# Two recurrences of a decoder step: the finished output rows go through the scalar engine and Pool, not through the vector engine

## The chip, the cores and the metric

The kernel runs on one core of a Trainium2 chip. The metric is the device time of one execution in microseconds (us), lower is better; three executions of the kernel before give a median of 2104.81 us (2101.04 to 2106.07). A core has five engines that run their own instruction streams side by side and wait for each other by semaphores: TensorE (PE, matmuls; its weight loads are shown as PEld), VectorE (DVE), ScalarE (ACT), GpSimd (POOL) and SyncE (SP, which here issues the DMAs). Matmul results land in PSUM; everything else works from SBUF.

## The reference

Two layers run over 1040 prompt tokens and 8 sample sequences of 4 tokens (1072 rows of 1024 features). Layer one has four mLSTM heads and an RG-LRU branch, layer two has four GLA heads. Each layer is a normalised input projection, a recurrence over chunks, an output projection, and then

```python
out = jnp.einsum('ble,ed->bld', mix, w_out)
y = x + _rmsnorm(out, post_g).astype(x.dtype)
```

with `_rmsnorm(x, g) = x * rsqrt(mean(x*x) + 1e-6) * g`. The change concerns this last line, in both layers.

## The kernel before, in words

Each layer has a projection stage and a recurrence stage (`stage_mix_a`, tiles named `ma_...`, and `stage_mix_c`, tiles named `mc_...`). A recurrence runs over nine blocks of rows (eight of 128, a last one of 48) and four heads, which makes 36 steps; step n works on block n // 4 and head n % 4. The order on each engine is the order in which the Python code emits it; there is no scheduler.

In step n TensorE runs, in this order: the first transposes of step n+1 (`part_a`), the first half of the output product of step n-1 (`out(n-1, 0)`, which is `O.products`, line 1476), a sample sequence's state read and update (`unit`), the second half of that output product, the turning of step n's head (`part_c`: line 1895 in the first layer, 2883 in the second) and the products of step n+1 (`part_b`: 1872, 1876 and 1884, or 2863, 2867 and 2872). The output product adds the heads of a block up in two PSUM banks, 512 columns each, splitting every operand into a high and a low part (three matmuls instead of one).

The mixed head reaches that product over three engines: DVE multiplies it with its gate (`part_m`, lines 2150 and 3146), ACT writes the high part (2028 and 3037), POOL writes the low part (`lo_head`, 2284, and `lo`, 3192). In the second layer both halves of `out` wait for POOL's low part; in the first layer the first half waits only for POOL's `lru_lo` (2289), and the second half for `lo_head`.

When the fourth head of a block is in, the block is finished in the next step, the one with n % 4 = 0. ACT squares both banks and sums each (`post_act`, 1499), DVE adds the two sums, ACT takes Ln and Exp (`root`, 1492 and 1494). DVE then scales each bank by that root and the gain in place (`post_dve`, 1512) and adds it to the residual rows (1515). Only then may TensorE write these two banks again (`out_read`). ACT does `post_act` ahead of its own `part_m` in that step, DVE does `post_dve` behind its `part_m`, so the next step's state update on DVE (2124 or 3102) is queued behind it.

Some steps carry more. In the first layer, steps 9, 17, 25 and 33 also finish a group of sample sequences on DVE (`sample_num`, lines 2202 to 2206): three copies, two adds, a scaling and a division, all ahead of DVE's `part_m` of that step; TensorE's `part_b` of the next step waits for this `part_m` (semaphore `ma_mix_plain_ready`). In the second layer, POOL scales the state after every step (`scale_state`, 3185) and, in steps 1, 9 and 17, also a sample head (`sample_head`, 3199), for which ACT waits in `stack_hi` (3023) before it does `part_m`.

SP stores the finished rows at step n % 4 = 1 and loads the next residual rows at n % 4 = 2.

Of the kernel before, what the change touches and what calls it, by code (L numbers as in the profile page):

```python
# [20 lines left out]
P = 128  # L21
D = 1024
# [4 lines left out]
NC = 9  # L27
# [8 lines left out]
H = 4  # L36
# [1340 lines left out]
class OutRing:  # L1377


    def __init__(self, S, a, name, early, late, order, layer, x_d, y_d):  # L1380
        self.w_low = a.sb(f"{name}_wout_lo", [P, 16, D], F32R)
        self.S, self.x_d, self.y_d = S, x_d, y_d
        self.early, self.late, self.order = early, late, order
        self.w_hi = a.sb(f"{name}_wout_hi", [P, 16, D], F32R)
        self.m_hi = a.sb(f"{name}_mix_hi", [P, 8, P], F32R)
        self.m_lo = a.sb(f"{name}_mix_lo", [P, 8, P], F32R)
        self.yx = a.sb(f"{name}_residual", [P, D])
        self.post = a.sb(f"{name}_post", [P, D])
# [100 lines left out]
    def root(self, act, c, rows):  # L1489
        st = self.stat  # L1490
        act.wait_ge(self.sq_sum, c + 1)
        act.activation(st[0:rows, 3:4], st[0:rows, 2:3], ACT.Ln, scale=1.0 / D, bias=self.S.eps[0:rows, :]).then_inc(self.post_rstd, 1)
        act.wait_ge(self.post_rstd, 2 * c + 1)
        act.activation(st[0:rows, 4:5], st[0:rows, 3:4], ACT.Exp, scale=-0.5).then_inc(self.post_rstd, 1)

    def post_act(self, act, ps, c, junk):
        for half in range(2):
            act.wait_ge(self.m_used, self.used(4 * c + 3) - 1 + half)
            act.activation(junk, ps[:, 6 + half, :], ACT.Square, accum_out=self.stat[:, half:half + 1]).then_inc(self.squares, 1)
            act.wait_ge(self.squares, self.per * c + half + 1)  # L1500
        self.root(act, c, P)

    def post_dve(self, dve, ps, c):
        st = self.stat
        dve.wait_ge(self.squares, self.per * c + 2)
        dve.tensor_tensor(st[:, 2:3], st[:, 0:1], st[:, 1:2], ALU.add).then_inc(self.sq_sum, 1)
        dve.wait_ge(self.post_rstd, 2 * c + 2)
        dve.wait_ge(self.y_stored, 16)
        dve.wait_ge(self.x_in, 16 * c + 16)
        for half in range(2):  # L1510
            cols = slice(half * 512, half * 512 + 512)
            dve.scalar_tensor_tensor(out=ps[:, 6 + half, :], in0=ps[:, 6 + half, :], scalar=st[:, 4:5],
                                     in1=self.post[:, cols], op0=ALU.mult, op1=ALU.mult).then_inc(self.scaled, 1)
            dve.wait_ge(self.scaled, 2 * c + half + 1)
            ins = dve.tensor_tensor(self.yx[:, cols], ps[:, 6 + half, :], self.yx[:, cols], ALU.add)
            ins.then_inc(self.out_read, 1)
        dve.wait_ge(self.out_read, 2 * c + 2)
        dve.sem_inc(self.y_ready, 1)

    def tail_act(self, act, ps, buf):  # L1520
# [7 lines left out]
        self.root(act, 8, LAST)  # L1528

    def tail_dve(self, dve, ps, buf):  # L1530
# [8 lines left out]
        dve.wait_ge(self.post_rstd, 2 * NC)  # L1539
# [18 lines left out]
    def roots_of_y(self, act):  # L1558
        x = self.S.next
        act.wait_ge(self.sq_sum, NC + 1)  # L1560
        act.activation(x[:, 27:36], x[:, 18:27], ACT.Ln, scale=1.0 / D, bias=self.S.eps[:]).then_inc(self.post_rstd, 1)
        act.wait_ge(self.post_rstd, 2 * NC + 1)
# [51 lines left out]
def stage_mix_a(nc, S, scr_d, lru_d, row_d, w_early, w_late, post_d, x_d, y_d, c0_d, out_cp, out_cs, first, gain_d):  # L1614
    with ExitStack() as ctx:
# [131 lines left out]
        with nc.Block() as block:  # L1747
            @block.sync
            def _(sp):
# [56 lines left out]
                for n in range(NSTEP):  # L1806
# [12 lines left out]
                    if h == 1 and c:  # L1819
                        O.store_y(sp, c - 1, P)  # L1820
                    if h == 2 and c:
                        O.load_x(sp, c, P if c < 8 else LAST)
# [156 lines left out]
            def _(act):  # L1979
# [81 lines left out]
                for n in range(NSTEP):  # L2061
# [15 lines left out]
                    if h == 1 and c:  # L2077
                        O.square_y(act, c - 1, P, junk)
# [8 lines left out]
            def _(dve):  # L2087
# [132 lines left out]
                for n in range(NSTEP):  # L2220
# [32 lines left out]
                    if h == 0 and c:  # L2253
                        O.post_dve(dve, ps, c - 1)
# [7 lines left out]
            def _(pool):  # L2262
# [47 lines left out]
                for n in range(NSTEP):  # L2310
# [4 lines left out]
                    lo_head(n)  # L2315
                    if n + 1 < H:
# [311 lines left out]
def stage_mix_c(nc, S, scr_d, w_early, w_late, post_d, x_d, y_d, s0_d, out_sp, out_ss, first):  # L2628


    with ExitStack() as ctx:
# [115 lines left out]
        with nc.Block() as block:  # L2747
            @block.sync
            def _(sp):
# [47 lines left out]
                for n in range(NSTEP):  # L2797
# [12 lines left out]
                    if h == 1 and c:  # L2810
                        O.store_y(sp, c - 1, P)
                    if h == 2 and c:
# [264 lines left out]
            def _(dve):  # L3077
# [72 lines left out]
                for n in range(NSTEP):  # L3150
# [18 lines left out]
                    if h == 0 and c:  # L3169
                        O.post_dve(dve, ps, c - 1)  # L3170
# [8 lines left out]
            def _(pool):  # L3179
# [69 lines left out]
                for n in range(NSTEP):  # L3249
# [11 lines left out]
                    lo(n)  # L3261
                    if n + 1 < H:
# [177 lines left out]
```

## Time and profile before

| | |
|---|---|
| three runs, median (lowest to highest) | 2104.81 us (2101.04 to 2106.07) |
| the profiled execution, its own time | 2107.68 us |
| its span, first to last instruction | 2105.9 us |
| busy: PE, PEld | 2029.1 us (96%), 1805.7 us (86%) |
| busy: DVE, ACT, POOL | 1246.5 (59%), 793.4 (38%), 267.2 us (13%) |
| mean granted TensorE clock | 0.979 of full speed |

A busy share is the mean over the four stages. The two recurrences fill about 700 to 1080 us and 1650 to 2105 us of the span. All row times below are counted from the start of the span.

### The profile page before, as it was taken

To read this page: it belongs to the slowest core of one execution; us is meant where nothing else is said; L and a number is where in the kernel's file an instruction comes from. 1 tells how busy PE (TensorE), PEld (TensorE's weight loads), DVE (VectorE), ACT (ScalarE), POOL (GpSimd) and SP (SyncE) were. 2 spreads that over 40 slices of the span, in tenths; PEclk is the share of its full clock that TensorE was granted. 3 is DMA by queue.
4 is the path that set the end of the run, shared out by engine and by line. 5 is a ranking of instruction groups with operands and counts; after the bars stand their busy time and mean duration, and the time that the engine had idled before them with its cause. 6 is when DMAs were issued, how large, how long until landed. Compare 5 with 4: busy or idle time off the path is not lost. (4 is left out here: it accounts for less than half of the span.)

```text
span 2105.9 us, 33193 instructions
## 1 busy us (share of the span) xinstructions
PE 2029.1 (96%) x12862; PEld 1805.7 (86%) x12862; DVE 1246.5 (59%) x2213; ACT 793.4 (38%) x1476; POOL 267.2 (13%) x378
## 2 busy tenths in 40 slices
PE   7999999999999899999969999999999799999997
PEld 7999999999999677787649999999999677777774
DVE  5466676555664666666656557766645465455543
ACT  5555543332331543443334434332212343333323
POOL 0000000000000521111100000000000452223221
PEclk9999999999999899999969999999999899999999
DMA  3121232452333655555342232444334554545442
GB/s 140 56 61 52 65 103 76 139 163 83 113 103 109 228 166 154 161 162 164 93 137 75 82 103 72 124 151 140 107 102 116 175 174 163 183 166 181 160 154 72
DMA packets 210407, 264.92 MB, mean 126 GB/s; under 512 B 49284, under 2 KB 157060, under 8 KB 208216
## 3 DMA queue, kind: packets, MB, share of 16 engines
q1 hardware_dynamic: 210264, 262.95, 39.8%
q8 instruction: 97, 1.59, 0.3%
q14 instruction: 46, 0.38, 0.1%
HBM read 172.91 MB, written 89.99 MB: 125 GB/s over the span
## 5 line engine op out<-in xcount | busy, mean ns | idle before, releaser
L588 DVE TENSOR_TENSOR pa_stage<-pa_ps,pa_stage 128x536 f32<-128x536 f32 x110 | 77.1, 713 | 123.3 <-PE pa_ps L555 112.7
L402 PE MATMUL pa_ps<-a_XT_hi,pa_w_hi 128*128 128x358 f32 x576 | 133.2, 340 | 0.3 <-PEq L209 0.3
L588 DVE TENSOR_TENSOR pc_stage<-pc_ps,pc_stage 128x536 f32<-128x536 f32 x110 | 77.1, 713 | 94.2 <-PE pc_ps L555 72.2
L402 PE MATMUL pa_ps<-a_XT_hi,pa_w_lo 128*128 128x358 f32 x576 | 125.9, 327 | 0.0
L402 PE MATMUL pa_ps<-a_XT_lo,pa_w_hi 128*128 128x358 f32 x576 | 125.8, 326 | 0.0
L1476 PE MATMUL mc_ps<-mc_wout_hi,mc_mix_hi 128*128 128x512 f32 x256 | 105.8, 413 | 5.0 <-POOL mc_mix_lo L3192 5.0
L555 PE MATMUL pc_ps<-c_XT_hi,pc_w_hi 128*128 128x268 f32 x384 | 110.2, 287 | 0.0
L555 PE MATMUL pa_ps<-a_XT_hi,pa_w_lo 128*128 128x268 f32 x384 | 110.1, 287 | 0.0
L555 PE MATMUL pc_ps<-c_XT_hi,pc_w_lo 128*128 128x268 f32 x384 | 110.1, 287 | 0.0
L555 PE MATMUL pc_ps<-c_XT_lo,pc_w_hi 128*128 128x268 f32 x384 | 110.1, 287 | 0.0
L555 PE MATMUL pa_ps<-a_XT_lo,pa_w_hi 128*128 128x268 f32 x384 | 110.0, 287 | 0.0
L555 PE MATMUL pa_ps<-a_XT_hi,pa_w_hi 128*128 128x268 f32 x384 | 109.8, 286 | 0.0
L402 PEld LDWEIGHTS pa_ps<-a_XT_hi,pa_w_hi 128*128 128x128 f32 x576 | 100.2, 189 | 5.9 <-issue 0.6
L1476 PE MATMUL ma_ps<-ma_wout_hi,ma_mix_hi 128*128 128x512 f32 x256 | 104.7, 409 | 0.0
L1476 PE MATMUL mc_ps<-mc_wout_hi,mc_mix_lo 128*128 128x512 f32 x256 | 101.1, 395 | 0.0
L1476 PE MATMUL mc_ps<-mc_wout_lo,mc_mix_hi 128*128 128x512 f32 x256 | 100.7, 393 | 0.0
L1476 PE MATMUL ma_ps<-ma_wout_hi,ma_mix_lo 128*128 128x512 f32 x256 | 100.3, 392 | 0.0
L1476 PE MATMUL ma_ps<-ma_wout_lo,ma_mix_hi 128*128 128x512 f32 x256 | 99.9, 390 | 0.0
L402 PEld LDWEIGHTS pa_ps<-a_XT_hi,pa_w_lo 128*128 128x128 f32 x576 | 99.6, 189 | 0.0
L402 PEld LDWEIGHTS pa_ps<-a_XT_lo,pa_w_hi 128*128 128x128 f32 x576 | 99.4, 189 | 0.0
L3102 DVE TENSOR_TENSOR mc_state<-mc_ps,mc_state 128x512 f32<-128x512 f32 x64 | 41.3, 687 | 76.8 <-PE mc_ps L2872 76.1
L3185 POOL TENSOR_TENSOR mc_state<-mc_state,gf 128x512 f32<-128x512 f32 x72 | 74.7, 1059 | 86.7 <-DVE mc_state L3102 86.7
(576 smaller groups left out, 5954.8 us busy)
## 6 DMA issues: line engine op xcount, KB each, us to landing
pa_w_raw<-in_w_a SPq DMA_DIRECT2D x57, 512.0 KB, 4.6
pc_w_raw<-in_w_c SPq DMA_DIRECT2D x49, 512.0 KB, 4.5
scr_c<-pc_stage SPq DMA_DIRECT2D x48, 512.0 KB, 3.2
scr_a<-pa_stage SPq DMA_DIRECT2D x40, 512.0 KB, 3.2
mc_sample_state<-in_s SPq DMA_DIRECT2D x32, 512.0 KB, 4.6
out_s_s<-mc_sample_state SPq DMA_DIRECT2D x32, 512.0 KB, 2.8
ma_sample_state<-in_c SPq DMA_DIRECT2D x32, 257.0 KB, 4.1
out_c_s<-ma_sample_state SPq DMA_DIRECT2D x32, 257.0 KB, 3.0
```

The costliest lines, as they stand in the source:

```text
L402: ins = pe.matmul(self.ps[:, 3 * s + t, 0:TC], w[:, k, :], x[:, k, t * TC:(t + 1) * TC], start=(k == 0 and j == 0), stop=(k == KT - 1 and ...
L555: ins = pe.matmul(bank[:, half, :], a[:, k, :], b[:, k, cols], start=(k == 0 and j == 0), stop=(k == KH - 1 and j == 2))
L588: dve.tensor_tensor(dst, self.out(p, product), x, ALU.add).then_inc(self.added, 1)
L1476: ins = pe.matmul(ps[:, 6 + half, :], m[:, at, :], w, start=first and j == 0, stop=last and j == 2)
L3102: ins = dve.tensor_tensor(cst[:, n % H, d, :], ps[:, 4 + d, :], cst[:, n % H, d, :], ALU.add)
L3185: ins = pool.tensor_tensor(cst[:, h, d, :], cst[:, h, d, :], factor, ALU.mult)
```

## The change

`post_dve` is gone. In `post_act`, ACT now copies each bank to a new SBUF tile (`out_copy`) right behind its square; the sum of the two squares is no longer a DVE add but folded into the bias of ACT's Ln by one more small activation (Identity). The root's three steps follow on ACT. The new `post_pool` lets POOL multiply the copy by the gain, then by the root, then add it to the residual rows, each in four pieces of 256 columns. POOL does this behind its `lo_head` or `lo` of the step with n % 4 = 0. SP's store of the rows, the loading of the next residual rows and, in the first layer, ACT's `square_y` move one step later. The rows of the last, short block are finished as before.

```diff
     def post_act(self, act, ps, c, junk):
         for half in range(2):
             act.wait_ge(self.m_used, self.used(4 * c + 3) - 1 + half)
-            act.activation(junk, ps[:, 6 + half, :], ACT.Square, accum_out=self.stat[:, half:half + 1]).then_inc(self.squares, 1)
+            act.activation(junk, ps[:, 6 + half, :], ACT.Square, accum_out=st[:, half:half + 1]).then_inc(self.squares, 1)
+            if c and half == 0:
+                act.wait_ge(self.y_ready, c)
+            act.activation(self.out[:, half * 512:half * 512 + 512], ps[:, 6 + half, :], ACT.Copy).then_inc(self.out_read, 1)
             act.wait_ge(self.squares, self.per * c + half + 1)
-        self.root(act, c, P)
+        act.activation(st[:, 2:3], st[:, 0:1], ACT.Identity, scale=1.0 / D, bias=self.S.eps[:]).then_inc(self.post_rstd, 1)
+        act.wait_ge(self.post_rstd, 3 * c + 1)
+        act.activation(st[:, 3:4], st[:, 1:2], ACT.Ln, scale=1.0 / D, bias=st[:, 2:3]).then_inc(self.post_rstd, 1)
+        act.wait_ge(self.post_rstd, 3 * c + 2)
+        act.activation(st[:, 4:5], st[:, 3:4], ACT.Exp, scale=-0.5).then_inc(self.post_rstd, 1)
-    def post_dve(self, dve, ps, c):
-        st = self.stat
-        dve.wait_ge(self.squares, self.per * c + 2)
-        dve.tensor_tensor(st[:, 2:3], st[:, 0:1], st[:, 1:2], ALU.add).then_inc(self.sq_sum, 1)
...
-            dve.scalar_tensor_tensor(out=ps[:, 6 + half, :], in0=ps[:, 6 + half, :], scalar=st[:, 4:5],
-                                     in1=self.post[:, cols], op0=ALU.mult, op1=ALU.mult).then_inc(self.scaled, 1)
-            dve.wait_ge(self.scaled, 2 * c + half + 1)
-            ins = dve.tensor_tensor(self.yx[:, cols], ps[:, 6 + half, :], self.yx[:, cols], ALU.add)
-            ins.then_inc(self.out_read, 1)
+    def post_pool(self, pool, c):
+        pool.wait_ge(self.y_stored, 16)
+        pool.wait_ge(self.out_read, 2 * c + 2)
+        parts = [slice(q * D // 4, (q + 1) * D // 4) for q in range(4)]
+        for cols in parts:
+            ins = pool.tensor_tensor(self.out[:, cols], self.out[:, cols], self.post[:, cols], ALU.mult)
+        ins.then_inc(self.scaled, 1)
+        pool.wait_ge(self.scaled, 2 * c + 1)
+        pool.wait_ge(self.post_rstd, 3 * c + 3)
+        for cols in parts:
+            ins = pool.tensor_scalar(self.out[:, cols], self.out[:, cols], self.stat[:, 4:5], None, ALU.mult)
+        ins.then_inc(self.scaled, 1)
+        pool.wait_ge(self.scaled, 2 * c + 2)
+        pool.wait_ge(self.x_in, 16 * c + 16)
+        for cols in parts:
+            ins = pool.tensor_tensor(self.yx[:, cols], self.out[:, cols], self.yx[:, cols], ALU.add)
+        ins.then_inc(self.y_ready, 1)
...
@@ SP, both layers
-                    if h == 1 and c:
+                    if h == 2 and c:
                         O.store_y(sp, c - 1, P)
-                    if h == 2 and c:
+                    if h == 3 and c:
                         O.load_x(sp, c, P if c < 8 else LAST)
@@ ACT, first layer
-                    if h == 1 and c:
+                    if h == 2 and c:
                         O.square_y(act, c - 1, P, junk)
@@ DVE, both layers
                     part_m(n)
-                    if h == 0 and c:
-                        O.post_dve(dve, ps, c - 1)
@@ POOL, both layers (second layer shown)
                     lo(n)
+                    if h == 0 and c:
+                        O.post_pool(pool, c - 1)
```

How this moves instructions on POOL, in the second layer around the end of the first block (step 4 into step 5). Before, from the low part of step 4's head to that of step 5's head:

```order
L3192 TENSOR_TENSOR mc_mix_lo<-mc_mix_plain,mc_mix_hi 128x512
L3185 TENSOR_TENSOR mc_state<-mc_state,gf 128x512 x2
L3225 TENSOR_TENSOR mc_stack<-mc_sample_in,mc_stack 128x32
L3214 COPY mc_q_masked<-mc_sample_in 128x2x4
L3192 TENSOR_TENSOR mc_mix_lo<-mc_mix_plain,mc_mix_hi 128x512
```

And the same place in the changed kernel, whose line numbers are a few higher:

```order
L3197 TENSOR_TENSOR mc_mix_lo<-mc_mix_plain,mc_mix_hi 128x512
L1510 TENSOR_TENSOR mc_out_copy<-mc_out_copy,mc_post 128x256 x4
L1515 TENSOR_SCALAR mc_out_copy<-mc_out_copy,mc_post_stat 128x256 x4
L1520 TENSOR_TENSOR mc_residual<-mc_out_copy,mc_residual 128x256 x4
L3190 TENSOR_TENSOR mc_state<-mc_state,gf 128x512 x2
L3230 TENSOR_TENSOR mc_stack<-mc_sample_in,mc_stack 128x32
L3219 COPY mc_q_masked<-mc_sample_in 128x2x4
L3197 TENSOR_TENSOR mc_mix_lo<-mc_mix_plain,mc_mix_hi 128x512
```

Twelve pieces now stand between the low part of step 4's head and everything that POOL does for step 5, the low part of step 5's head included.

On ACT, in the second layer in step 4, from the copy of a sample tile to the high part of the mixed head (`mc_mix_hi`) and the norm of the next head. Before:

```order
L3023 ACTIVATE mc_stack<-mc_sample_in 128x2x32
L1499 ACTIVATE mc_normed,mc_post_stat<-mc_ps 128x512 x2
L1492 ACTIVATE mc_post_stat<-mc_post_stat,eps 128x1
L1494 ACTIVATE mc_post_stat<-mc_post_stat 128x1
L3037 ACTIVATE mc_mix_hi<-mc_mix_plain 128x512
L2983 ACTIVATE mc_normed,mc_small<-mc_ps 128x512
```

In the changed kernel:

```order
L3030 ACTIVATE mc_stack<-mc_sample_in 128x2x32
L1494 ACTIVATE mc_normed,mc_post_stat<-mc_ps 128x512
L1497 ACTIVATE mc_out_copy<-mc_ps 128x512
L1494 ACTIVATE mc_normed,mc_post_stat<-mc_ps 128x512
L1497 ACTIVATE mc_out_copy<-mc_ps 128x512
L1499 ACTIVATE mc_post_stat<-mc_post_stat,eps 128x1
L1501 ACTIVATE mc_post_stat<-mc_post_stat 128x1
L1503 ACTIVATE mc_post_stat<-mc_post_stat 128x1
L3044 ACTIVATE mc_mix_hi<-mc_mix_plain 128x512
L2990 ACTIVATE mc_normed,mc_small<-mc_ps 128x512
```

Two copies of a bank and one more small activation now stand ahead of the high part of the mixed head.

## Rows read from the trace of the kernel before

**Rows 1.** Page: busy us (share of the span) and instructions of each engine.

```profile
PE 2029.1 (96%) x12862; PEld 1805.7 (86%) x12862; DVE 1246.5 (59%) x2213; ACT 793.4 (38%) x1476; POOL 267.2 (13%) x378
```

**Rows 2.** Windows: length, busy us (instructions) by engine, clock, DMA; second layer, then first.

```profile
1716.93:1729.13 12.20, 12.20 (x63) 8.91 (x62) 8.48 (x17) 5.19 (x15) 3.76 (x5) 1.00 0.42 151
1778.70:1791.32 12.62, 12.62 (x67) 9.10 (x66) 5.55 (x12) 5.25 (x14) 3.77 (x5) 1.00 0.61 217
773.35:783.13 9.78, 9.78 (x57) 7.95 (x56) 5.60 (x18) 3.16 (x10) 1.59 (x3) 1.00 0.69 193
803.50:815.12 11.62, 10.27 (x58) 7.79 (x56) 7.80 (x27) 5.90 (x19) 1.68 (x3) 1.00 0.54 179
1049.62:1061.85 12.23, 10.74 (x40) 6.30 (x39) 5.95 (x24) 6.08 (x21) 1.19 (x3) 0.72 0.49 122
```

**Rows 3.** Timeline, first layer, steps 8-9: start, duration, engine, line, operation, [idle before <-releaser].

```profile
795.51 0.48 ACT L2006 ACTIVATE ma_inter<-ma_ps,tok 128x257 f32<-128x257 f32 x1 [0.52 <-PE ma_ps L1884]
...
797.74 0.87 DVE L2124 SCALAR_TENSOR_TENSOR ma_state<-ma_state,wc,ma_ps 128x257 f32<-128x257 f32 x2
...
802.97 0.84 DVE L2202 COPY ma_sample_inter_part<-ma_sample_inter 32x129 f32<-32x129 f32 x3
...
804.37 0.47 DVE L2206 SCALAR_TENSOR_TENSOR ma_sample_num<-ma_sample_num,tok,ma_ps 32x257 f32<-32x257 f32 x1
...
806.20 0.47 DVE L2150 TENSOR_TENSOR ma_mix_plain<-ma_ps,ma_z 128x128 f32<-128x128 f32 x2
...
806.77 1.10 PE L1884 MATMUL ma_ps<-ma_v,ma_kw 128*128 128x257 f32 x4 [1.06 <-issue]
```

**Rows 4.** Tiles ma_post_stat and ma_residual: DVE's part, ns min/median/max, first and last start.

```profile
L1512 DVE SCALAR_TENSOR_TENSOR ma_ps<-ma_ps,ma_post_stat,ma_post x16: 749/755/759, 754.2 to 1044.2; 128x512 f32<-128x512 f32 x16
...
L1515 DVE TENSOR_TENSOR ma_residual<-ma_ps,ma_residual x16: 691/691/692, 755.0 to 1045.0; 128x512 f32<-128x512 f32 x16
```

**Rows 5.** Timeline, second layer, step 4: ACT, POOL and PE.

```profile
1717.57 0.60 ACT L1499 ACTIVATE mc_normed<-mc_ps 128x512 f32<-128x512 f32 x1 [2.76 <-PE mc_ps L2883]
1718.06 0.20 ACT L1499 ACTIVATION_READ_ACCUMULATOR mc_normed<-mc_ps 128x1 f32 x1
1718.29 0.60 ACT L1499 ACTIVATE mc_normed<-mc_ps 128x512 f32<-128x512 f32 x1
...
1719.26 0.30 ACT L1492 ACTIVATE mc_post_stat<-mc_post_stat,eps 128x1 f32<-128x1 f32 x1 [0.29 <-DVE mc_post_stat L1506]
1719.59 0.20 ACT L1494 ACTIVATE mc_post_stat<-mc_post_stat 128x1 f32<-128x1 f32 x1
1719.70 0.62 ACT L3037 ACTIVATE mc_mix_hi<-mc_mix_plain 128x512 fp32r<-128x512 f32 x1
...
1720.40 1.29 POOL L3192 TENSOR_TENSOR mc_mix_lo<-mc_mix_plain,mc_mix_hi 128x512 fp32r<-128x512 f32 x1 [5.12 <-ACT mc_mix_hi L3037]
...
1722.19 0.47 PE L1476 MATMUL mc_ps<-mc_wout_hi,mc_mix_hi 128*128 128x512 f32 x1
```

**Rows 6.** Timeline, ACT, end of the second layer: a bank copied behind an accumulator read.

```profile
2098.11 0.19 ACT L1526 ACTIVATION_READ_ACCUMULATOR mc_ps<-first_head_c 48x1 f32 x1
2098.20 0.58 ACT L1524 ACTIVATE first_head_c<-mc_ps 48x512 f32<-48x512 f32 x1
```

**Rows 7.** Timeline, POOL: pieces of 256 columns, a state scaling, a one-operand fill.

```profile
1673.04 2.11 POOL L1447 TENSOR_TENSOR mc_wout_lo<-wout_c_early,mc_wout_hi 128x256 fp32r<-128x256 f32 x3
...
1698.30 6.26 POOL L1447 TENSOR_TENSOR mc_wout_lo<-wout_c_late,mc_wout_hi 128x256 fp32r<-128x256 f32 x8 [1.55 <-ACT mc_wout_hi L1429]
1704.52 2.04 POOL L3185 TENSOR_TENSOR mc_state<-mc_state,gf 128x512 f32<-128x512 f32 x2
...
1083.71 1.00 POOL L312 MEMSET wout_c_early<- 128x1072 f32 x1 [13.39 <-POOLq L86]
```

**Rows 8.** Timeline, second layer, step 9: POOL scales a sample head, ACT waits for it.

```profile
1776.83 0.30 POOL L3199 TENSOR_TENSOR mc_k_decayed<-first_head_c,gf 128x64 f32<-128x64 f32 x1
...
1777.23 0.26 ACT L3023 ACTIVATE mc_stack<-mc_k_decayed 128x64 fp32r<-128x64 f32 x1 [3.71 <-POOL mc_k_decayed L3199]
```

**Rows 9.** Timeline, DVE, first layer: step 2 beside eight POOL pieces, step 5 without.

```profile
726.80 0.34 DVE L2131 SCALAR_TENSOR_TENSOR ma_small<-ma_num 128x1 f32<-128x1 f32 x1
...
729.93 0.35 DVE L2141 TENSOR_SCALAR ma_normed<-ma_gated,ma_small 128x256 f32<-128x256 f32 x1
...
758.48 0.16 DVE L2131 SCALAR_TENSOR_TENSOR ma_small<-ma_num 128x1 f32<-128x1 f32 x1
...
760.69 0.35 DVE L2141 TENSOR_SCALAR ma_normed<-ma_gated,ma_small 128x256 f32<-128x256 f32 x1 [0.55 <-ACT ma_small L2015]
```

More of the change, by code:

```diff
@@ L1387, in __init__ @@
         self.yx = a.sb(f"{name}_residual", [P, D])
+        self.out = a.sb(f"{name}_out_copy", [P, D])
         self.post = a.sb(f"{name}_post", [P, D])
@@ L1487, in used, with post_act @@
         return n + 1 + (n + 1) // H
-    def root(self, act, c, rows):
+    def post_act(self, act, ps, c, junk):
         st = self.stat
[L1491 to L1496, printed above, removed]
@@ L1500, in post_act @@
             act.wait_ge(self.squares, self.per * c + half + 1)
-        self.root(act, c, P)
-    def post_dve(self, dve, ps, c):
-        st = self.stat
-        dve.wait_ge(self.squares, self.per * c + 2)
-        dve.tensor_tensor(st[:, 2:3], st[:, 0:1], st[:, 1:2], ALU.add).then_inc(self.sq_sum, 1)
[L1507 to L1511, printed above, removed]
-            dve.scalar_tensor_tensor(out=ps[:, 6 + half, :], in0=ps[:, 6 + half, :], scalar=st[:, 4:5],
-                                     in1=self.post[:, cols], op0=ALU.mult, op1=ALU.mult).then_inc(self.scaled, 1)
-            dve.wait_ge(self.scaled, 2 * c + half + 1)
-            ins = dve.tensor_tensor(self.yx[:, cols], ps[:, 6 + half, :], self.yx[:, cols], ALU.add)
-            ins.then_inc(self.out_read, 1)
-        dve.wait_ge(self.out_read, 2 * c + 2)
-        dve.sem_inc(self.y_ready, 1)
+        act.activation(st[:, 2:3], st[:, 0:1], ACT.Identity, scale=1.0 / D, bias=self.S.eps[:]).then_inc(self.post_rstd, 1)
@@ L1527, in tail_act @@
                            accum_out=self.stat[0:LAST, half:half + 1]).then_inc(self.squares, 1)
-        self.root(act, 8, LAST)
+        st = self.stat
+        act.wait_ge(self.sq_sum, 1)
+        act.activation(st[0:LAST, 3:4], st[0:LAST, 2:3], ACT.Ln, scale=1.0 / D, bias=self.S.eps[0:LAST, :]).then_inc(self.post_rstd, 1)
+        act.wait_ge(self.post_rstd, 25)
+        act.activation(st[0:LAST, 4:5], st[0:LAST, 3:4], ACT.Exp, scale=-0.5).then_inc(self.post_rstd, 1)
     def tail_dve(self, dve, ps, buf):
@@ L1538, in tail_dve @@
         dve.tensor_tensor(st[0:LAST, 2:3], st[0:LAST, 0:1], st[0:LAST, 1:2], ALU.add).then_inc(self.sq_sum, 1)
-        dve.wait_ge(self.post_rstd, 2 * NC)
+        dve.wait_ge(self.post_rstd, 26)
         dve.wait_ge(self.scaled, 18)
@@ L1559, in roots_of_y @@
         x = self.S.next
-        act.wait_ge(self.sq_sum, NC + 1)
+        act.wait_ge(self.sq_sum, 2)
         act.activation(x[:, 27:36], x[:, 18:27], ACT.Ln, scale=1.0 / D, bias=self.S.eps[:]).then_inc(self.post_rstd, 1)
-        act.wait_ge(self.post_rstd, 2 * NC + 1)
+        act.wait_ge(self.post_rstd, 27)
         act.activation(x[:, 27:36], x[:, 27:36], ACT.Exp, scale=-0.5).then_inc(self.post_rstd, 1)
@@ L2315, in _ @@
                     lo_head(n)
+                    if n % H == 0 and n:
+                        O.post_pool(pool, n // H - 1)
                     if n + 1 < H:
@@ L2809, in _ @@
                         store_state(u)
-                    if h == 1 and c:
+                    if h == 2 and c:
                         O.store_y(sp, c - 1, P)
-                    if h == 2 and c:
+                    if h == 3 and c:
                         O.load_x(sp, c, P if c < 8 else LAST)
@@ L3168, in _ @@
                     part_m(n)
-                    if h == 0 and c:
-                        O.post_dve(dve, ps, c - 1)
                     if u is not None and u % NSEQ == NSEQ - 1:
```

## The prediction, made before the changed kernel was run

> **What bounds the kernel now.** I read the page's busy line first, then windows over single steps of both recurrences, then the timeline of a step that finishes a block. The busy line shows TensorE at 96% of the span, DVE at 59%, POOL at 13% [rows 1]: work taken from DVE is worth something only where TensorE waits for DVE. In the windows the reader is to compare length with PE's busy time [rows 2]. In the second layer a step that finishes a block lasts 12.20 us with PE busy for all of it: nothing to gain there. In the first layer an ordinary step takes 9.78 us, all busy. PE has holes only where sample sequences are finished: 11.62 us with 10.27 busy in step 9 (17 and 25 have the same shape), 12.23 with 10.74 in step 33, at a granted clock of 0.72, half speed for part of it. The cause stands in the timeline [rows 3]: ACT could read the new product at 795.51, but DVE began its state update at 797.74, 2.23 us later, since it was still scaling and adding the finished rows. From there DVE runs to its multiplication at 806.20, and PE resumes at 806.77 after 1.06 us without work. What the change can win at most is the excess of three steps (11.62 - 9.78 = 1.84 each) and step 33's hole (1.49): 7.0 us of 2105.
>
> **The change, part by part.** The sum is made against the profiled execution, 2107.68 us, which is 2.87 above the median of the runs, 2104.81; I add the result to the median. It removes from DVE, per block, 2 x 0.755 + 2 x 0.691 = 2.9 us and an add [rows 4], and gives ACT two copies and one small activation, POOL twelve pieces.
>
> *Term 1, ACT in the second layer.* ACT now reaches the high part of the mixed head later. Before, the second square began at 1718.29 and the high part at 1719.70, 1.41 us on [rows 5]. A copy of a bank starts 0.09 behind an accumulator read and takes 0.58 [rows 6]; a square lets the next instruction start after 0.49 [rows 5], so a copy costs between 0.49 and 0.58. The second square thus starts 0.35 to 0.44 later. From there: 0.49 + 0.09 + (0.49 to 0.58) + 0.33 for the Identity (the pitch from Ln to Exp) + 0.33 + 0.11 = 1.84 to 1.93. Together the high part is 0.78 to 0.96 late; the DVE hop of 0.29 that goes is inside this. POOL's low part ended at 1721.69 and PE's first output product began at 1722.19 [rows 5], so 0.50 was spare, of which some 0.1 is the handover. PE then stands 0.4 to 0.55, I take 0.45 (0.2 to 0.8) for the seven full blocks at steps 4 to 28: **3.2 us** (1.4 to 5.6).
>
> *Term 2, POOL in the second layer.* Behind that low part stand twelve pieces of 256 columns. A two-operand piece takes 0.70 (2.11 for three) to 0.78 (6.26 for eight) [rows 7]: eight cost 5.6 to 6.3. The one-operand multiplication does not occur in this trace. Below, the fill bounds it: 1.00 for 1072 columns, 0.24 for 256; above, the two-operand piece [rows 7]. I take the middle, 0.5, so 2.0 for four (1.0 to 2.8). With 0.3 to 0.5 for three handovers the burst is 8.1 (6.9 to 9.6). Queued behind it are the state scaling (2.04 [rows 7]), two small operations (0.4 together, an estimate from 0.30 for 64 columns [rows 8]) and the next low part (1.29 [rows 5]): 8.1 + 2.04 + 0.4 + 1.29 = 11.8 against a PE step of 12.20 [rows 2]. That just fits, by 0.4; at the upper end each of five ordinary blocks stalls 1.1. In the blocks at steps 8 and 16, the next step has ACT wait for POOL's sample head [rows 8]: 8.1 + 2.04 + 0.30 + 0.1 + 0.24 + 0.62 + 0.1 + 1.29 = 12.8, with the high part now in the chain, against 12.62 for such a step [rows 2], 0.2 late. **0.4 us** (0 to 9.0).
>
> The GPSIMD pieces invite a rule: the Trainium skill, GPSIMD Engine Reference, section 4.1 (Engine selection), says that an operation with one input runs at about line rate on GpSimd while one with two is about twice as slow as on DVE. By it the scaling piece would be near the fill's price, the burst some 1.0 shorter, term 2 nothing and the sum 0.4 smaller; no run so far shows that piece, and I keep the middle.
>
> *Term 3, the first layer's steps 9, 17, 25 and 33.* DVE is rid of the finished rows, so it may start 2.23 us earlier [rows 3]. But POOL now works beside it for 8 us of the same step. A stretch of small DVE operations beside eight POOL pieces took 3.13 us (726.80 to 729.93) and without them 2.21 (758.48 to 760.69), one operation 0.34 instead of 0.16 [rows 9]: +0.92. The copies and adds of the finished samples take 1.40 alone (802.97 to 804.37 [rows 3]); five operations that each get in after one POOL piece take 5 x 0.70 = 3.5: +2.1. So -2.23 + 0.92 + 2.1 = +0.8 for each step: **3.2 us**. Below, if POOL holds nothing up, the holes go: -7.0. Above, if scaling and division wait for a piece as well, some 1.1 more each: +7.6.
>
> *Term 4, the last full block of the second layer*, ahead of shorter steps: term 1 and a little of term 2, **0.6** (0 to 2).
>
> *Costed at nothing, with the cover.* In the first layer ACT's copies lie in a step where ACT is busy for 5.90 of 11.62 us [rows 2], and its high part is wanted only by the second half of the output product. POOL's burst there fits too: 8.1 + 1.59 of its own [rows 2] is 9.7 against 9.78; if the pieces are dearer, that cover is gone first (0 to 5.6 over the four blocks not in term 3). The two banks come free earlier, behind ACT's copies, but PE never waited for them in a step that was busy throughout. SP's store and load and ACT's square of the rows move one step, behind a POOL that has ended by then; SP issues only DMAs here.
>
> Sum: 3.2 + 0.4 + 3.2 + 0.6 = 7.4 (bounds -5.6 and about +30): 2115.1 on the profile's scale, 2112.2 on the median's.
>
> **The rivals.** *(a) Faster: DVE's relief decides.* If POOL's pieces hardly hold DVE, the four holes close by their full 7.0, and ACT's delay costs about 0.3 x 7 = 2: -5, about 2100. It decides as soon as the stretch of DVE in step 9 grows by less than the 2.23 it gains. For it: DVE's multiplications there read PSUM, and the copies are short. Against it: the +0.92 [rows 9].
>
> *(b) POOL becomes the bound.* From about 0.6 us for a one-operand piece on, POOL's low part is late in every block. At 0.85 the burst is 9.5, 1.4 longer: 5 x 1.0 + 2 x 1.6 more in the second layer, 4 x 1.3 in the first: 3.2 + 8.3 + 5.2 + 3.2 + 0.6 = 20.5, about 2125. For it: how little room term 2 leaves. Against it: one operand less to read than a piece of 0.70.
>
> *(c) The first layer comes out even.* The earlier start pays for what POOL takes, terms 1, 2 and 4 stay: +4.2, about 2109, which is no change. For it: -2.23 and +3.0 are near each other, and both rest on few rows.
>
> *(d) Every DVE operation in these steps waits for a whole POOL piece.* Then the upper end of term 3 holds, 7.6 for 3.2: +11.8, about 2117. For it: 0.34 against 0.16 [rows 9]; against it: the widths differ among the operations, and only some were stretched. The Trainium skill, SBUF — State Buffer, section "Who interferes with whom", states that a DVE instruction with two SBUF inputs and a GpSimd instruction that reads SBUF share a port pair, and that whoever has it holds it for a whole instruction; the small operation's 0.34 agrees.
>
> **How the numbers follow.** A measurement of this kernel tells about 0.3%, 6.3 us, from no change. Chances: forecast 0.35, (c) 0.25, (b) 0.15, (d) 0.13, (a) 0.12. Slower by more than 6.3: half of the forecast (0.19), all of (b) and (d) (0.28), a quarter of (c) (0.06), in sum 0.53. Faster: half of (a), 0.06. No change: the rest, 0.41. The time is the forecast's, 2112. The range leaves out half of (a) below and the upper half of (b): 2102 to 2125. Cases of slower and even hold nearly all; the forecast's own range is 2107 to 2117.
>
> **What would show it.** Term 1: in the second layer's step 4 the high part starts 0.8 to 1.0 later behind the second square's place, and PE's first output product waits for POOL's low part, about 0.45. Term 2: the pieces' durations, and the wait in the next step's output product; a long one there means (b). Term 3: lengths of steps 9, 17, 25 and 33, above 11.6 for the forecast, about 9.8 to 10.5 for (a), 13 and more for (d), and stretched DVE copies beside POOL pieces. The prediction is wrong if PE has no new holes in the second layer, or if POOL's small pieces cost much more than 0.8.

## The result and the profile after

The changed kernel takes 2122.52 us (median of four, 2120.29 to 2125.66), the kernel before 2103.33 on the same chip: ratio 1.0081, 95% interval 1.0067 to 1.0096, so some 14 to 20 us slower. The forecast was 2112, within 2102 to 2125: the direction is as forecast, the size was forecast at less than half of what was measured. Between the two profiled executions the span grows by 15.5 us (2105.9 to 2121.5). The busy line of the page of the changed kernel, beside that of before [rows 1]:

```profile
PE 2035.7 (96%) x12862; PEld 1809.7 (85%) x12862; DVE 1217.8 (57%) x2133; ACT 810.3 (38%) x1524; POOL 413.5 (19%) x570
```

POOL gained 146 us of work for 192 pieces, and PE, with the same instructions, is still 96% busy. Where the time went is seen in windows over single steps: length, then busy us (instructions) of PE, PEld, DVE, ACT, POOL, the granted clock, DMA. Second layer, steps 4, 5, 9, 31 and 33, then first layer, steps 9 and 17:

```profile
1718.01:1730.55 12.54, 12.49 (x64) 8.99 (x62) 5.76 (x12) 6.23 (x18) 8.14 (x10) 1.00 0.43 148
1730.55:1743.52 12.97, 12.46 (x63) 8.99 (x62) 5.63 (x12) 3.42 (x9) 8.40 (x13) 1.00 0.43 142
1781.20:1795.63 14.43, 12.90 (x67) 9.17 (x66) 5.74 (x12) 5.27 (x15) 8.85 (x14) 1.00 0.42 144
2059.64:2074.33 14.69, 14.69 (x67) 8.64 (x65) 5.21 (x11) 2.96 (x7) 3.32 (x3) 0.88 0.34 101
2083.47:2097.12 13.65, 11.84 (x49) 7.09 (x48) 3.53 (x9) 4.53 (x12) 9.06 (x11) 0.75 0.22 79
802.50:814.74 12.24, 10.02 (x57) 7.87 (x56) 8.41 (x23) 4.55 (x15) 5.06 (x9) 1.00 0.34 108
885.82:899.69 13.87, 11.63 (x57) 9.33 (x56) 8.42 (x23) 4.55 (x15) 5.14 (x9) 0.88 0.30 96
```

Before, an ordinary step of the second layer took 12.20 and step 9 took 12.62 [rows 2]. Comparing all step lengths, the second layer grew by 15.0 us and the first by 1.9:

| steps | longer by, us each | together |
|---|---|---|
| second layer, finishing steps 4, 8, ... 28 | 0.30 to 0.34 | 2.2 |
| second layer, the step behind: 5, 13, 21; 25, 29; 9, 17 | 0.79; 0.57; 1.81 | 7.1 |
| second layer, steps 31 to 33 | +1.51, -0.64, +4.23 | 5.1 |
| first layer, steps 9, 17, 25, 33 | +0.63, +2.24, +0.67, -0.82 | 2.7 |
| all other steps, of them the first of each layer most | | -0.3 |

The rest, -1.3 us, lies outside the recurrences. Steps 31 and 33 run in part at the lower of TensorE's two clock levels, 1.2 instead of 2.4 GHz (a mean of 0.88 and 0.75). In step 31 PE is busy throughout, and the kernel with two-column pieces below, in which POOL's passes are short, has the same step 31 (+1.55) and step 32 (-0.64). So these two are not the work of POOL's pieces: the first is the clock, the second the end of a wait of 0.57 that PE had for DVE in step 32 of the kernel before.

Now what stands behind each row. ACT, POOL and PE in the second layer, step 4 into step 5 (start, duration, engine, line, operation, idle before and its releaser), against [rows 5]:

```profile
1718.64 0.60 ACT L1494 ACTIVATE mc_normed<-mc_ps 128x512 f32<-128x512 f32 x1 [2.76 <-PE mc_ps L2890]
...
1719.23 0.59 ACT L1497 ACTIVATE mc_out_copy<-mc_ps 128x512 f32<-128x512 f32 x1
1719.70 0.60 ACT L1494 ACTIVATE mc_normed<-mc_ps 128x512 f32<-128x512 f32 x1
...
1721.53 0.62 ACT L3044 ACTIVATE mc_mix_hi<-mc_mix_plain 128x512 fp32r<-128x512 f32 x1
1722.23 1.27 POOL L3197 TENSOR_TENSOR mc_mix_lo<-mc_mix_plain,mc_mix_hi 128x512 fp32r<-128x512 f32 x1 [5.88 <-ACT mc_mix_hi L3044]
...
1723.46 2.87 POOL L1510 TENSOR_TENSOR mc_out_copy<-mc_out_copy,mc_post 128x256 f32<-128x256 f32 x4
...
1723.56 0.50 PE L1477 MATMUL mc_ps<-mc_wout_hi,mc_mix_hi 128*128 128x512 f32 x1
...
1726.43 3.63 POOL L1515 TENSOR_SCALAR mc_out_copy<-mc_out_copy,mc_post_stat 128x256 f32<-128x256 f32 x4
...
1730.15 2.79 POOL L1520 TENSOR_TENSOR mc_residual<-mc_out_copy,mc_residual 128x256 f32<-128x256 f32 x4
...
1732.90 2.04 POOL L3190 TENSOR_TENSOR mc_state<-mc_state,gf 128x512 f32<-128x512 f32 x2
...
1735.24 1.27 POOL L3197 TENSOR_TENSOR mc_mix_lo<-mc_mix_plain,mc_mix_hi 128x512 fp32r<-128x512 f32 x1
...
1736.57 0.50 PE L1477 MATMUL mc_ps<-mc_wout_hi,mc_mix_hi 128*128 128x512 f32 x1 [0.52 <-POOL mc_mix_lo L3197]
```

From the first square to the high part ACT needs 2.89 us, before 2.13; PE's first output product follows the square by 4.92, before 4.62. (PE shows next to no hole there; the 0.30 is in the distance of the two starts.) Then POOL's twelve pieces run from 1723.46 to 1732.94, 9.5 us, and the next low part ends at 1736.51: PE waits for this. The middle pass is the surprise, 3.63 us for four pieces with one tensor operand where two operands took 2.87 and 2.79. Over all 32 pieces of each pass in this layer (ns: minimum, median, maximum):

```profile
L1510 POOL TENSOR_TENSOR mc_out_copy<-mc_out_copy,mc_post x32: 717/737/796, 1723.5 to 2080.7; 128x256 f32<-128x256 f32 x32
L1515 POOL TENSOR_SCALAR mc_out_copy<-mc_out_copy,mc_post_stat x32: 923/927/931, 1726.4 to 2084.3; 128x256 f32<-128x256 f32 x32
```

And DVE in the first layer, steps 8 and 9, against [rows 3]:

```profile
794.52 0.87 DVE L2131 SCALAR_TENSOR_TENSOR ma_state<-ma_state,wc,ma_ps 128x257 f32<-128x257 f32 x2 [1.68 <-PE ma_ps L1891]
795.32 0.42 DVE L2126 TENSOR_TENSOR ma_num<-ma_inter,ma_ps 128x257 f32<-128x257 f32 x1
...
795.97 0.67 DVE L2140 TENSOR_TENSOR ma_small<-ma_small,tok 128x1 f32<-128x1 f32 x1
796.67 0.16 DVE L2141 RECIPROCAL ma_small<-ma_small 128x1 f32<-128x1 f32 x1
796.87 0.73 DVE L2142 SCALAR_TENSOR_TENSOR ma_gated<-ma_num,ma_small,ma_og 128x256 f32<-128x256 f32 x1
...
800.50 1.16 DVE L2209 COPY ma_sample_inter_part<-ma_sample_inter 32x129 f32<-32x129 f32 x3
801.70 0.28 DVE L2211 TENSOR_TENSOR ma_sample_num<-ma_sample_inter_part,ma_sample_inter 32x129 f32<-32x129 f32 x1
...
803.58 0.65 DVE L2140 TENSOR_TENSOR ma_sample_small<-ma_sample_small,tok 32x1 f32<-32x1 f32 x1
...
805.83 0.47 DVE L2157 TENSOR_TENSOR ma_mix_plain<-ma_ps,ma_z 128x128 f32<-128x128 f32 x2
```

DVE starts its state update as soon as ACT starts on the same product, the 2.23 us are won. But from there to its multiplication it needs 11.31 us, before 8.46 (797.74 to 806.20): +2.85. The net, 0.62, is what the step grew by; PE's hole in it went from 1.35 to 2.22 and its busy time from 10.27 to 10.02. POOL's pieces run from 795.19 to 804.89, most of that stretch.

### The profile page after: what moved, and what is told of

It is laid out like the page before. It is cut to its first block and busy times, and to the rows that moved or that the text cites. A ratio compares the mean times of both kernels' runs of the same rounds, so it can differ in the third digit from the quotient of the medians.

```text
span 2121.5 us, 33353 instructions
## 1 busy us (share of the span) xinstructions
PE 2035.7 (96%) x12862; PEld 1809.7 (85%) x12862; DVE 1217.8 (57%) x2133; ACT 810.3 (38%) x1524; POOL 413.5 (19%) x570
## 3 DMA queue, kind: packets, MB, share of 16 engines
q8 instruction: 97, 1.59, 0.3%
## 5 line engine op out<-in xcount | busy, mean ns | idle before, releaser
L1477 PE MATMUL mc_ps<-mc_wout_hi,mc_mix_hi 128*128 128x512 f32 x256 | 107.0, 418 | 12.2 <-POOL mc_mix_lo L3197 11.8
```

What stands on the lines that cost most here:

```text
L1477: ins = pe.matmul(ps[:, 6 + half, :], m[:, at, :], w, start=first and j == 0, stop=last and j == 2)
```

## The experiments

Theory Q (the queue): in the second layer the time is POOL's burst behind one low part and ahead of the next, and the tensor_scalar piece makes it too long. Rival A: ACT's two copies, ahead of the high part, cost most. For the first layer, theory P (the port): DVE operations that read two SBUF operands wait for POOL's tensor_tensor pieces; rival: any POOL work beside DVE costs the same. The diffs are shortened to what an edit comes to; it is made in the changed kernel unless the text says otherwise. Ratios below are to the kernel before on the same chip, whose median was 2105.6 to 2106.1 us in these sessions.

**A cheaper middle pass.**

```diff
-            ins = pool.tensor_scalar(self.out[:, cols], self.out[:, cols], self.stat[:, 4:5], None, ALU.mult)
+            ins = pool.tensor_tensor(self.out[:, cols], self.out[:, cols], self.stat[:, 4:5].to_broadcast([P, D // 4]), ALU.mult)
```

> The middle pass multiplies by the root as a tensor_tensor whose second operand is the root broadcast along the row, the form in which POOL already scales the state (2.04 us for two of 512 columns, so 0.51 for 256), in place of the tensor_scalar that took 0.92 a piece. Queue theory (what POOL has queued behind the low part decides the second layer): the burst shrinks from 9.6 to about 8.0 us; the extra 0.57 to 0.80 us of steps 5, 13, 21, 25, 29 vanishes, the 1.81 us of steps 9 and 17 fall to 0.2-0.4, the last block gains up to 1.6; the first layer's steps 9, 17, 25, 33 gain 0.2-0.5 each. In sum 8 to 10 us less than the changed kernel: about 2113 us. Rival (ACT's later high part is the cost): piece prices on POOL are covered, time stays at 2120-2124, the steps after a finished block keep their length.

Measured: 2116.04 us, ratio 1.0049 (1.0028 to 1.0071): about 7 us of the 17 gone, where 8 to 10 were expected. The piece takes 0.61, a little over the 0.51 expected. Windows over steps 5 and 9 of the second layer:

```profile
1733.71:1745.90 12.19, 12.19 (x63) 8.91 (x62) 5.54 (x12) 3.41 (x9) 7.18 (x11) 1.00 0.44 152
1783.62:1796.75 13.13, 12.89 (x68) 9.17 (x66) 5.60 (x12) 5.27 (x15) 7.59 (x12) 1.00 0.46 159
```

Steps 5, 13, 21, 25, 29 are back at their old length, steps 9 and 17 keep 0.51 instead of 1.81 (0.2 to 0.4 expected), step 33 is back at 9.44 without a wait. Q holds; the 0.30 of the finishing steps stay. In the first layer step 25 is 2.13 longer than before, as half clock (0.88) falls into it; steps 9 and 17 are 0.45 and 0.43 longer.

**Pieces of two columns.**

```diff
-        parts = [slice(q * D // 4, (q + 1) * D // 4) for q in range(4)]
+        parts = [slice(q * D // 4, q * D // 4 + 2) for q in range(4)]
```

> All twelve pieces stay, with all waits, but each works on 2 columns instead of 256 (the remaining columns of the residual rows are left without the output product). ACT's copies, the moved store and load, and DVE's relief remain. Queue theory: POOL's burst falls to about 1 us; in the second layer only the 0.30-0.34 us of the seven steps that finish a block remain (2.3 us), in the first layer steps 9, 17, 25, 33 lose their holes (9.8 to 10.3 us instead of 11.6 before and 12.3 after), 5 to 7 us less than before: in sum 3 to 5 us under the kernel before, 2098-2101 us. Rival (ACT's copies cost most): the second layer stays 10 us or more longer than before, 2108-2118 us.

This kernel leaves most columns of the rows without the output product. Measured: 2100.70, ratio 0.9974 (0.9963 to 0.9984). First layer, steps 9 and 33, then second layer, steps 4 and 5:

```profile
803.90:813.71 9.81, 9.81 (x58) 7.96 (x57) 5.98 (x19) 4.55 (x15) 1.59 (x3) 1.00 0.41 135
1044.39:1051.98 7.59, 7.59 (x40) 4.60 (x39) 4.45 (x18) 3.07 (x12) 0.62 (x2) 1.00 0.46 132
1706.27:1718.77 12.50, 12.46 (x64) 8.99 (x63) 5.55 (x12) 6.22 (x18) 6.07 (x17) 1.00 0.43 148
1718.77:1730.96 12.19, 12.19 (x64) 8.91 (x62) 5.54 (x12) 3.41 (x9) 3.75 (x5) 1.00 0.46 152
```

With all waits kept and POOL's work taken out, the change would have been a gain. Of steps 4 to 29 in the second layer only the finishing ones are longer, by 0.31 (2.2 in sum), so A is right for 0.31 a step and no more. In the first layer three holes of 1.8 close, and step 33 falls from 12.23 to 7.59: 1.49 of hole, and the rest because the clock, half for part of it before (0.72, [rows 2]), is 1.00.

**The same work, spread over three steps** (first layer as before).

```diff
-                    if h == 0 and c:
-                        O.post_pool(pool, c - 1)
+                    if c:
+                        O.post_pool(pool, c - 1, h)   # blocks 0 to 5: gain at h = 0, root at h = 1, residual at h = 2
```

> First layer as before. Second layer as changed, but in blocks 1 to 6 the three passes of POOL stand behind the low parts of three successive steps (gain, root, residual; store one step, load two steps later); the last two blocks unchanged. POOL does the same work. Queue theory: the extra of steps 5, 9, 13, 17, 21, 25 (0.57 to 1.81, 6.5 us in sum) vanishes; the 0.30-0.34 at the finishing steps, 0.57 at step 29 and about 5 us at the end remain: 8 us over the kernel before, about 2111 us. Rival (POOL's work as such, or ACT's copies, slows the layer wherever it stands): about 15 us over before, 2118 us.

Measured: 2111.60, ratio 1.0030 (1.0018 to 1.0043). Steps 5 and 9, then step 33, where nothing was spread:

```profile
1729.47:1741.66 12.19, 12.19 (x64) 8.91 (x62) 5.54 (x12) 3.41 (x9) 7.28 (x9) 1.00 0.44 151
1779.33:1791.95 12.62, 12.62 (x67) 9.10 (x66) 5.54 (x12) 5.25 (x14) 7.28 (x9) 1.00 0.48 165
2075.80:2089.42 13.62, 11.80 (x48) 7.07 (x48) 3.53 (x9) 4.52 (x12) 9.05 (x11) 0.75 0.22 80
```

POOL runs the same pieces, and steps 5 to 25 are back at their lengths of before. Where nothing was spread the waits stay: step 29 keeps its 0.57 and step 33 a hole of 1.82. It was the place in the queue, not the work.

**The last full block by DVE** (first layer as before).

```diff
+                    if h == 0 and c == 8:
+                        O.post_dve(dve, ps, c - 1)    # and no copies on ACT, no pieces on POOL for this block
```

> First layer as before; second layer as changed, but the last full block is finished by DVE as before (no copies, no pieces at step 32). Queue theory: step 33's 4.2 us over before (1.81 of it a wait for POOL, the rest at half clock behind it) goes; steps 4 to 29 keep their 9.4 us in sum: about 2113-2116 us, where the second layer changed in full would be at 2117-2121. Rival (the tail is long for another reason, such as the clock alone): step 33 stays above 12 us.

Measured: 2116.16, ratio 1.0048 (1.0031 to 1.0064). Step 33 lasts 10.96 without a hole (13.65 changed, 9.41 before); steps 4 to 29 are 9.4 longer than before, in the changed kernel 9.3. Q holds for the wait; part of steps 32 and 33 is at half clock still (0.84 in step 33), and half-clock time moved from step 34 (1.58 shorter), so the end comes out 1 us longer than before.

**Four forms of a piece.**

```diff
-                ins = pool.tensor_scalar(x, x, r, None, ALU.mult)
+                form = ("ts", "imm", "copy", "tt")[q] if mid == "mixed" else mid
+                if form == "ts":
+                    ins = pool.tensor_scalar(x, x, r, None, ALU.mult)
+                elif form == "imm":
+                    ins = pool.tensor_scalar(x, x, 0.5, None, ALU.mult)
+                elif form == "copy":
+                    ins = pool.tensor_copy(x, self.post[:, cols])
+                else:
+                    ins = pool.tensor_tensor(x, x, r.to_broadcast([P, w]), ALU.mult)
```

> The changed kernel, with the four pieces of the middle pass in four forms: tensor_scalar by the root, tensor_scalar by a constant, tensor_copy (of the gain), tensor_tensor by the broadcast root; most of the output is not scaled by the root. If the tile operand makes the 0.92 us, the constant is at 0.24-0.5 and the copy too; if the operation itself does, the constant is at 0.9 too; the broadcast piece is at 0.51-0.52. A theory of one price for all one-operand work on POOL gives 0.92 for the copy as well.

Most of this kernel's output is not scaled by the root. Measured, in the second layer (2121.77 us, one run; ns: minimum, median, maximum):

```profile
L1610 POOL TENSOR_SCALAR mc_out_copy<-mc_out_copy,mc_post_stat x8: 922/922/926, 1733.8 to 2083.6; 128x256 f32<-128x256 f32 x8
L1612 POOL TENSOR_SCALAR mc_out_copy<-mc_out_copy x8: 847/848/849, 1734.7 to 2084.5; 128x256 f32<-128x256 f32 x8
L1614 POOL COPY mc_out_copy<-mc_post x8: 393/396/399, 1735.5 to 2085.2; 128x256 f32<-128x256 f32 x8
L1616 POOL TENSOR_TENSOR mc_out_copy<-mc_out_copy,mc_post_stat x8: 611/612/615, 1735.8 to 2085.6; 128x256 f32<-128x256 f32 x8
```

The tensor operand of the scalar makes 0.07 of the 0.92; the rest stays with a constant in its place, so it belongs to this form of the operation. A copy is at 0.40, so it is not the number of operands. The same product as a tensor_tensor with a broadcast operand costs a third less.

**A spare burst in the first layer** (kernel before, POOL's eight pieces, gain and root, on a spare tile).

```diff
                     lo_head(n)
+                    if n % H == 0 and n:
+                        spare_burst(n // H - 1)
```

> The kernel before, with eight added POOL pieces (four multiplications by the gain, four by the root) on a spare tile behind lo_head of each finishing step of the first layer; nothing waits for them but POOL's own next instruction. Contention theory: DVE's small operations beside these 6.7 us are stretched as in the changed kernel, part_m of steps 9, 17, 25 and 33 comes 1.5 to 2.5 us later and PE's hole grows by as much: 6 to 10 us in sum, 2109-2113 us, ordinary steps unchanged. Rival (DVE is not held up by POOL, the hole in the changed kernel has another cause): steps 9, 17, 25, 33 keep 11.6 us, 2103 us.

Measured: 2108.68, ratio 1.0022 (1.0011 to 1.0033); steps 9 and 17 grow by 0.35, not by 1.5 to 2.5: a miss. Step 25 grows by 1.99 with the same hole as step 9 (1.69), at a clock of 0.87. In this kernel DVE is still at its finished rows when the gain pieces run, which read PSUM and keep their lengths, and the finished samples come after the last piece.

**The spare burst with a third pass**: residual-like additions, or a second pass of root pieces.

```diff
+            ins = pool.tensor_tensor(x[:, cols], x[:, cols], self.post[:, cols], ALU.add)           # one kernel
+            ins = pool.tensor_scalar(x[:, cols], x[:, cols], self.stat[:, 4:5], None, ALU.mult)     # the other
```

> The spare burst again, now with its third pass: four tensor_tensor pieces with both operands in SBUF, twelve pieces as in the changed kernel, still on a spare tile that nothing waits for. Port theory (a DVE operation with two SBUF operands waits for a POOL tensor_tensor piece, one with a PSUM operand or beside a tensor_scalar piece does not): the third pass runs from about 801.7 to 804.6 in step 9, beside the finished samples' copies and small operations; these are stretched (0.84 to about 1.1 for the copies, 0.15 to 0.65 for a small tensor_tensor, 0.47 to 0.72 for the gating), steps 9 and 17 come to 12.4-13.4 us where the eight-piece burst gave 11.97 and no burst 11.62. Rival (any POOL work beside DVE holds it equally, so the eight pieces' 0.35 only grows in proportion): 12.1-12.2 us.

> As the spare burst with twelve pieces, but the third pass is four tensor_scalar pieces (0.92 each, so 0.8 us more of POOL's time than the tensor_tensor ones). Port theory: DVE's operations beside the third pass keep their lengths or grow by 0.1 at most, only what falls beside the low part behind it is stretched: steps 9 and 17 at 11.9-12.5 us, shorter than with tensor_tensor pieces although POOL works longer. Rival (time of POOL's work decides): longer than with the tensor_tensor third pass.

Measured: 2122.85 with the additions, ratio 1.0084 (1.0068 to 1.0101), and 2115.50 with root pieces, 1.0044 (1.0028 to 1.0061). Step 9's window and DVE's copies of finished samples (12 of 32x129), with additions, then with root pieces, then in the kernel before:

```profile
803.54:819.54 16.00, 13.18 (x58) 9.98 (x57) 9.66 (x28) 5.88 (x19) 4.24 (x8) 0.79 0.38 130
L2328 DVE COPY ma_sample_inter_part<-ma_sample_inter x12: 218/670/687, 803.3 to 1064.3; 32x129 f32<-32x129 f32 x12
```

```profile
804.23:816.98 12.75, 10.27 (x58) 7.79 (x56) 8.92 (x27) 5.89 (x19) 5.28 (x8) 1.00 0.51 163
L2328 DVE COPY ma_sample_inter_part<-ma_sample_inter x12: 216/404/444, 804.0 to 1058.2; 32x129 f32<-32x129 f32 x12
```

```profile
L2202 DVE COPY ma_sample_inter_part<-ma_sample_inter x12: 216/220/378, 803.0 to 1050.2; 32x129 f32<-32x129 f32 x12
```

DVE's multiplication stands 2.70 us into step 9 before, 3.04 with eight pieces, 3.83 with twelve of which eight are root pieces, 4.69 with additions. POOL works 0.8 us longer with the root pieces and DVE loses 0.9 less: what POOL does decides, not only how long. P's ordering is confirmed; its details are not: root pieces are not harmless (0.22 to 0.40 for a copy, where 0.1 at most was expected), and a copy, which has one SBUF operand, is held up as well. So what is shown is that POOL's pieces hold DVE up and that their kind matters; that shared reads are the reason is argued. Both step lengths missed: 16.00 where 12.4 to 13.4 was expected, since the clock is 0.79 in that step, and 12.75 where 11.9 to 12.5 was (14.40 in step 17, at a clock of 0.88). With root pieces POOL itself is late for step 5 (+1.03, PE waits 0.71 for its low part), which the expectation had not named; in this first block a fill of the spare tile (0.96) stands ahead of the pieces, and steps 13, 21 and 29 keep their lengths.

**ACT scales while it copies** (both layers).

```diff
-            act.activation(self.out[:, half * 512:half * 512 + 512], ps[:, 6 + half, :], ACT.Copy).then_inc(self.out_read, 1)
+    # behind part_m, once the root is there; POOL's middle pass is gone
+            act.activation(self.out[:, half * 512:half * 512 + 512], ps[:, 6 + half, :], ACT.Copy, scale=self.stat[:, 4:5]).then_inc(self.out_read, 1)
```

> Both layers, POOL in the place where the change put it, but ACT scales by the root while it copies, behind part_m, and POOL's middle pass is gone: eight pieces, 5.9 us. ACT theory for the 0.31 us of the finishing steps (two copies ahead of the high part): the high part is no later than before and the seven steps lose their 0.31. Queue theory: 5.9 + 2.04 + 0.4 + 1.29 = 9.6 us behind the low part, under 12.2, so no step of the second layer grows by more than 0.1. First layer: steps 9, 17, 25 end between 9.8 and 11.6, since two passes of pieces still stand beside DVE. In sum 2 to 7 us under the kernel before, ratio 0.997 to 0.999. Rival (copies anywhere on ACT delay the layer): the 0.31 stays or grows.

Measured: 2105.85, ratio 0.9995 (0.9986 to 1.0004): no change against before, where 2 to 7 us less were expected. In the second layer steps 4 to 31 have the old lengths to 0.01 us: with the copies moved behind the high part the 0.31 is gone, and rival A's share is settled. Step 33 is 1.61 longer, at a clock of 0.85 with PE busy throughout. In the first layer steps 9, 17 and 25 come to 11.3, only 0.3 under before, as eight tensor_tensor pieces still run beside DVE.

**The first layer alone, one step later.**

```diff
                     lo_head(n)
-                    if n % H == 0 and n:
+                    if n % H == 1 and n > H:      # block 7 stays in its step; store and load one step later too
                         O.post_pool(pool, n // H - 1)
```

(with ACT scaling as above, and the second layer as before the change)

> Second layer as before the change. In the first layer ACT writes the copy of each bank already multiplied by the root, behind its part_m of the finishing step; POOL only multiplies by the gain and adds to the residual rows (eight tensor_tensor pieces), and in blocks 0 to 6 does so one step later, behind lo_head of the step with h = 1, when the finished samples are through; the last full block stays in its step. Theory (DVE's wait in steps 9, 17, 25 and 33 is lost to its own finished rows, and POOL's two-operand pieces hurt only where small DVE operations stand on the path): steps 9, 17, 25 fall to 9.8 us as with the two-column pieces, step 33 to 8-11, ordinary steps stay within 0.2: 6 to 10 us less than before, ratio 0.995 to 0.997. Rival (any POOL burst in the layer costs as much as DVE is relieved of): ordinary steps 6, 10, 14 grow, ratio 0.999 or more.

Measured: 2099.18 (2097.49 to 2102.52), ratio 0.9971 (0.9961 to 0.9981): faster than both kernels, by the ratios some 6 us and 23 us. Steps 9 and 33:

```profile
803.90:813.71 9.81, 9.81 (x58) 7.95 (x57) 7.54 (x20) 4.56 (x15) 7.39 (x11) 1.00 0.37 120
1044.54:1053.98 9.44, 7.69 (x40) 4.62 (x39) 6.23 (x23) 3.17 (x13) 1.67 (x5) 1.00 0.40 112
```

Step 9 has no hole any more although POOL is busy for 7.39 us in its window: the pieces start when DVE's finished samples are through. No ordinary step behind the layer's first grew by more than 0.1.

## Why the prediction was right in its direction and too small

The time lies in the stated range because the range took in the lower half of rival (b), and it is (b)'s mechanism that came in the second layer, not the forecast's.

- **What bounds the kernel**: right but for two things. PE gained nothing from DVE's relief in the ordinary steps of the second layer, and the holes of the first layer's four steps were DVE's; both are shown by the two-column pieces. Step 32 of the second layer had a hole of 0.57 for DVE too, which was not looked at. And the 7.0 us that could be won at most left out the clock: with two-column pieces the four steps get 10.1 shorter, as step 33 runs at 1.00 instead of 0.72.
- **Term 1**, 3.2 us: 2.2. The high part came 0.76 later (forecast 0.78 to 0.96), the spare 0.5 covered the rest with a handover of 0.06 instead of 0.1.
- **Term 2**, 0.4 us: 7.1. This is the step that failed, and its failing number is the price of the one-operand piece: taken at 0.5, bounded above by the two-operand piece (0.70 to 0.78), measured at 0.92. "One operand less" was no bound. With the measured burst of 9.5 the prediction's own sum gives 9.5 + 2.04 + 0.4 + 1.29 = 13.2 against 12.20, 1.0 too long (measured 0.57 to 0.79), and 14.2 against 12.62, 1.6 (measured 1.81). The prediction's own sign of being wrong, small pieces at much more than 0.8, showed in this one form alone. The sentence on the Trainium skill's rule (GPSIMD Engine Reference, section 4.1, one-input operations at about line rate) pointed further the wrong way: the copy's 0.40 is under the two-operand piece's 0.73, the tensor_scalar is above it. The nearest row was overlooked: the state scaling [rows 7] is a multiplication by one value per row, in the broadcast form, at 1.02 for 512 columns; in the prediction it stands only as work in the queue.
- **Term 3**, 3.2 us: 2.7, and +0.63 and +0.67 in steps 9 and 25 where +0.8 was forecast, from +2.85 instead of +3.02 for DVE's stretch. That the sums agree is luck. The sum put 2.1 of it on the copies and adds of the finished samples, one wait for each of the five; these grew by 0.3 in all (the copies from 0.84 to 1.16, the adds not at all). What grew instead, beside the residual pieces, was the division of the finished samples: two small operations from 0.15 to 0.70 and 0.65 and the gating of the samples from 0.47 to 0.72, which the prediction had only in its upper bound. The Trainium skill's rule (SBUF — State Buffer, "Who interferes with whom": a DVE operation with two SBUF inputs contends with a GpSimd one that reads SBUF) fits what ran beside tensor_tensor pieces: the gating 0.73 for 0.48, a small tensor_tensor 0.67 for 0.16, while the two state updates and `ma_num`, which read PSUM, keep 0.87 and 0.42. It does not fit the two adds, which kept 0.28 and 0.27 at the end of the root pieces. Step 17's further 1.6 is the clock. In step 33 the hole grew like the others, from 1.49 to 2.14, but the clock rose from 0.72 to 0.85, so it came out 0.82 shorter.
- **Term 4**, 0.6 us: 5.1, for three reasons. In step 33, which lasts 9.4 us instead of 12.2, a burst of 9.5 leaves no room at all: PE waits 1.81, which the kernel with DVE on that block loses. The other 2.4 of that step are half clock (a mean of 0.75); the kernel with DVE on that block and the one in which ACT scales have 1.6 of it without any hole, so how much of it hangs on the wait stays open. Steps 31 and 32 (+1.51, -0.64) have other causes, as said at the table.
- **Costed at nothing**: held, but not by its sum. The ordinary first-layer steps 5, 13, 21 and 29 keep their lengths to 0.01 us, and PE waits for no bank. The sum set the burst and 1.59 of POOL's own work against a step of 9.78; with the measured burst of 9.7 (754.69 to 764.41) it would have forecast a wait of 1.5. None came, because only the first of POOL's operations behind the burst is due at once: it ends at 765.10, and PE begins the first half of the output product at 765.51. The reserve is 0.4 us.
- **Rivals**: the second layer went as (b), which put the switch at 0.6 us for that piece and 2125 us at 0.85 (its 8.3 for the second layer adds up to 8.2); its 5.2 us for the first layer's ordinary steps did not come, for the reason just given. (a) named a true gain: without POOL's pieces the kernel is 5 us faster. (c) was near for the first layer, which grew by 1.9 in all, but kept the forecast's term 2. (d) overstated the first layer: only some operations were held up, each by 0.2 to 0.6, less than a whole piece.

## What to carry to other kernels

Before moving work to another engine, price the very instruction that will be issued there; an operand fewer is no upper bound, and the same product may have a cheaper form. Then ask what stands behind the moved block in that engine's queue and how long until its next output is due: for six blocks the same pieces cost 6.5 us in one step and nothing spread over three. And place work on POOL where DVE runs nothing on the critical path that POOL's pieces hold up.

## What was not expected of the hardware

- POOL's 128x256 pieces: tensor_scalar 0.92 (0.85 with a constant), tensor_tensor 0.73, tensor_tensor with a broadcast operand 0.61, copy 0.40.
- PE at half clock (1.2 instead of 2.4 GHz) for part of a single step: step 17 of the first layer takes 13.87 at a granted 0.88, step 9 with the same hole (2.24 and 2.22) takes 12.24 at 1.00. The broadcast kernel has it in step 25 (hole 1.81) and not in 9 and 17 (1.81 and 1.82). And a hole is not needed: step 31 of the second layer takes 14.69 at 0.88 with PE busy throughout, before 13.18 at 1.00. So one to two us hang on where a half-clock stretch falls; what brings it was not settled.
